# Cached-key probabilities transposed in pairs into a bank of their own, in two attention layers

## The edit

The cached-key transpose moves from ahead of the next scores to the head of the same unit's other transposes. The parts of two units (j = 1 and 2, j = 3 and 4) lie side by side in bank 2 of psB, and ScalarE copies both at once, 256 columns, after the even one. All other transposed probabilities share bank 0 (banks 0 and 1 in turn before), and the keys, queries and context outputs go to bank 1 (bank 2 before). The scores' wait for the spare columns of psA is gone.

```
 def g_uses():
-    order = [(("k", 0, 0), 0, "ad"), (("k", 0, 1), 1, "ad"), (("q", 0), 2, "ad")]
+    order = [(("k", 0, 0), 0, "ad"), (("k", 0, 1), 2, "ad"), (("q", 0), 1, "ad")]
     ...
-            if j:
-                order.append((("pc", h, j), 4 + 2 * ((s + 1) % 2) + 1, "a"))
-            order.append((("p", h, j), s % 2, "a" if j % 2 else "d"))
-        order += [((*key,), 2, "ad") for key in rest(s)]
+            if j and j % 2 == 0:
+                order.append((("pc", h, j // 2 - 1), 2, "a"))
+            order.append((("p", h, j), 0, "a" if j % 2 else "d"))
+        order += [((*key,), 1, "ad") for key in rest(s)]
...
 def scores(u):
     ...
-    if u >= 5 and UNITS_G[u - 5][1]:
-        g_taken(pe, l, "pc", *UNITS_G[u - 5])
...
-def cache_probs_t(u):
-    h, j = UNITS_G[u]
-    if j == 0:
-        return
-    pe.wait_ge(s_p[l], u + 1)
-    pe.wait_ge(s_e[l], min(u + 2, len(UNITS_G)))
-    g_free(pe, l, "pc", h, j)
-    cache = lat_probs(l, j)[1]
-    pe.transpose(g_bank("pc", h, j), probs[u % 3][:, cache:cache + P], ident[:, :]).then_inc(s_t[l], 1)
-
 def probs_t(u):
     ...
     pe.wait_ge(s_p[l], u + 1)
     if j:
         n = len(lat_tiles(l, j))
-        o = lat_probs(l, j)[0]
+        o, cache = lat_probs(l, j)
+        if j % 2:
+            g_free(pe, l, "pc", h, j // 2)
+        at_ = (j - 1) % 2 * P
+        ins = pe.transpose(g_bank("pc", h, (j - 1) // 2)[:, at_:at_ + P], p[:, cache:cache + P], ident[:, :])
+        if j % 2 == 0:
+            ins.then_inc(s_t[l], 1)
     ...
     g_free(pe, l, "p", h, j)
...
 for s in SLOTS:
-    if 0 <= s - 2 < len(UNITS_G):
-        cache_probs_t(s - 2)
     if s + 1 < len(UNITS_G):
         scores(s + 1)
     if 0 <= s - 2 < len(UNITS_G):
         probs_t(s - 2)
...
 def take_probs(u):                                   # ScalarE
     ...
-    if j:
-        take(pt[h % 4][:, CACHE_TILE - 1, (j - 1) * P:j * P], g_bank("pc", h, j), "pc", h, j)
+    if j and j % 2 == 0:
+        take(pt[h % 4][:, CACHE_TILE - 1, (j - 2) * P:j * P], g_bank("pc", h, j // 2 - 1)[:, 0:2 * P],
+             "pc", h, j // 2 - 1)
```

More of the change, by code:

```diff
@@ L404, in g_uses @@
                     h, j = UNITS_G[s - 2]
-                    if j:
-                        order.append((("pc", h, j), 4 + 2 * ((s + 1) % 2) + 1, "a"))
-                    order.append((("p", h, j), s % 2, "a" if j % 2 else "d"))
-                order += [((*key,), 2, "ad") for key in rest(s)]
+                    if j and j % 2 == 0:
+                        order.append((("pc", h, j // 2 - 1), 2, "a"))
+                    order.append((("p", h, j), 0, "a" if j % 2 else "d"))
+                order += [((*key,), 1, "ad") for key in rest(s)]
                 if 0 <= s - 3 < len(UNITS_G):
-                    taken += [("pc", *UNITS_G[s - 3])] * (UNITS_G[s - 3][1] > 0) + [("p", *UNITS_G[s - 3])]
+                    h, j = UNITS_G[s - 3]
+                    if j and j % 2 == 0:
+                        taken.append(("pc", h, j // 2 - 1))
+                    taken.append(("p", h, j))
                 taken += rest(s - 1)
@@ L439, in g_bank @@
         def g_bank(*key):
[L440 to L443, removed]
+            return psB[:, G_USES[key][1], :]
         def g_filled(eng, l, *key):
@@ L704, in pv @@
                     for h in (2 * d, 2 * d + 1):
-                        g_taken(pe, l, "pc", h, NT - 1)
+                        g_taken(pe, l, "pc", h, 1)
                         g_taken(pe, l, "p", h, NT - 1)
```

## The program it belongs to

```
def gqa_attend(q, k, v, sink=None):       # layer 1; 16 heads, 4 key heads, head size 64
    ...
    s = jnp.einsum('bqkgd,blkd->bkgql', qblk, k) * scale
    p = jax.nn.softmax(s, axis=-1)
    return jnp.einsum('bkgql,blkd->bqkgd', p, v)
...
k_all = jnp.concatenate([cache_gqa_k[:, j], k], axis=1)
v_all = jnp.concatenate([cache_gqa_v[:, j], v], axis=1)
os_ = gqa_attend(q, k_all, v_all) @ gqa_w_o[j]
```

## Baseline

| what | before |
|---|---|
| time, median of 3 runs | 3271.68 us (3270.71 to 3272.24) |
| profiled execution: its own time / span of its trace | 3271.68 us / 3269.8 us |
| TensorE matmul busy | 3083.9 us, 94% of the span |
| VectorE busy | 2107.2 us, 64% |
| ScalarE busy | 1071.4 us, 33% |
| GpSimd busy | 403.9 us, 12% |
| mean granted TensorE clock | 0.967 |

### Profiler output for the unedited kernel

The page is one execution under the profiler, slowest core; times in us unless marked ns, Lnnn a source line. Parts: engine busy times, 40 slices in busy tenths (PEclk is TensorE's granted clock), DMA queues, the critical chain, the costliest instruction groups (busy, mean ns, idle before and its releaser), DMA issues.

```text
span 3269.8 us, 54337 instructions
## 1 busy us (share of the span) xinstructions
PE 3083.9 (94%) x21098; PEld 2813.1 (86%) x21098; DVE 2107.2 (64%) x4290; ACT 1071.4 (33%) x2074; POOL 403.9 (12%) x392
## 2 busy tenths in 40 slices
PE   8999999888999999998989899999989888999998
PEld 6899999766599999997865699999987668999998
DVE  7666666567756666656646566666666674766665
ACT  3222222326623222223335432222223563322221
POOL 3000000123310000003237310000012231000000
PEclk9999999889999999999988999999999899999999
DMA  8533323110023332330200223333321002122211
GB/s 336 198 116 128 115 97 113 54 55 1 22 95 129 120 124 91 114 116 31 78 30 6 93 78 116 112 120 117 127 73 52 4 1 91 65 78 77 67 62 45
DMA packets 47188, 289.96 MB, mean 89 GB/s; under 512 B 4945, under 2 KB 11345, under 8 KB 13265
## 3 DMA queue, kind: packets, MB, share of 16 engines
q1 hardware_dynamic: 47058, 288.21, 24.2%
HBM read 283.98 MB, written 4.21 MB: 88 GB/s over the span
## 4 chain that ended last, share of the span: by engine, by line
PE 89%; DVE 6%; ACT 2%; issue 1%; DMA 1%; POOL 0%; SPq 0%; POOLq 0%; DVEq 0%; ACTq 0%
PE psA L1945 39%; PE psB L1945 25%; PE psA L2046 3%; PE psA L2048 3%; PE psA L2047 3%; PE psB L1961 2%; PE psA L779 2%; PE psB L712 2%; PE psB L694 1%; PE psB L837 1%; PE psA L680 1%; DVE top L1671 1%; DVE top L1558 1%; DVE query L1514 1%; DMA m_stage<-w_mod_dram 1%
## 5 line engine op out<-in xcount | busy, mean ns | idle before, releaser
L1945 PE MATMUL psA<-h_hi,w_hi 128*128 128x322 f32 (+1 forms) x2848 | 661.2, 314 | 13.7 <-DVE h_lo L2378 13.7
L1945 PE MATMUL psA<-h_lo,w_hi 128*128 128x322 f32 (+1 forms) x2832 | 657.7, 313 | 0.0
L1945 PE MATMUL psA<-h_hi,w_lo 128*128 128x322 f32 x2816 | 648.4, 311 | 0.0
L2405 DVE SCALAR_TENSOR_TENSOR xT<-psB,mod,xT 128x128 f32<-128x128 f32 x1128 | 425.4, 433 | 249.8 <-PE psB L1945 249.8
L1945 PEld LDWEIGHTS psA<-h_hi,w_hi 128*128 128x128 f32 x2848 | 481.3, 190 | 17.1 <-issue 15.7
L1945 PEld LDWEIGHTS psA<-h_lo,w_hi 128*128 128x128 f32 x2832 | 482.7, 190 | 0.0
L1945 PEld LDWEIGHTS psA<-h_hi,w_lo 128*128 128x128 f32 x2816 | 480.1, 190 | 0.0
L2459 DVE TENSOR_SCALAR conv<-u_raw,vec_sb 128x642 f32<-128x642 f32 x176 | 108.3, 615 | 468.6 <-ACT u_raw L2244 468.6
L2244 ACT ACTIVATE u_raw<-psA 128x644 f32<-128x644 f32 x176 | 124.6, 708 | 741.2 <-PE psA L1945 741.2
L2290 DVE TENSOR_TENSOR w_lo<-w_stage,w_hi 128x512 fp32r<-128x512 f32 x496 | 345.9, 743 | 27.1 <-ACT w_hi L2163 27.0
L1945 PE MATMUL psB<-g_hi,wo_hi 128*128 128x322 f32 x1408 | 335.6, 320 | 23.7 <-DVE g_lo L2480 23.7
(11 more groups left out here) (257 smaller groups left out, 4526.3 us busy)
## 6 DMA issues: line engine op xcount, KB each, us to landing
w_stage<-weights_dram SPq DMA_DIRECT2D x124, 1024.0 KB, 4.9
m_stage<-w_mod_dram SPq DMA_DIRECT2D x96, 1024.0 KB, 8.3
wo_stage<-w_out_dram SPq DMA_DIRECT2D x44, 1024.0 KB, 4.8
yT_dram<-xT SPq DMA_DIRECT2D x8, 322.0 KB, 2.2
xT<-xT_dram SPq DMA_DIRECT2D x1, 1544.0 KB, 9.9
xT<-xT_dram SPq DMA_DIRECT2D x1, 1032.0 KB, 6.4
w_stage<-weights_dram SPq DMA_DIRECT2D x2, 512.0 KB, 17.8
rope_raw<-rope_dram SPq DMA_DIRECT2D x3, 256.0 KB, 2.7
```

The costliest lines, as they stand in the source:

```text
L1945: ins = pe.matmul(o, wp, xp[:, a:b], start=first and n == 0, stop=last and n == 2)
L2405: ins = dve.scalar_tensor_tensor(out=xT[:, d, c:c + w], in0=psB[:, bank, at_:at_ + w], scalar=gate[:, d, i:i + 1], in1=xT[:, d, c:c + w], ...
```

## Measured

The edit cost 1.3% of the run time.

The changed kernel takes 3312.91 us (median of 4 runs, 3310.05 to 3320.26) against 3271.19 us for the kernel before in the same series: a ratio of 1.0128, with a 95% interval of 1.0115 to 1.0141. The profiled execution has a span of 3310.7 us, 40.9 us more than before.

What follows compares the result with a forecast made beforehand. The prediction took attention's steady slots to be bound by a chain of waits through TensorE alone. Bank waits of +21 us and a saving of -10 us gave +11 us, so 3283 us, range 3259 to 3301.

Steps and rivals of the forecast that it cites:

- ScalarE's copy behind an exponential: Latent units in attention: TensorE's transposes wait for ScalarE to copy out the previous unit's bank, 0.33 us in 64 units, +21 us.
- The size of the bank's wait: In layer 1's slot shown, the bank comes free at 803.28, 0.33 us after the present start; 64 units, +21 us.
- a saving of 10 us in the other half: In the other 64 latent units, not following such a ScalarE copy, the 0.15 us stays saved: -10 us.
- the loop that closes through the `probs` buffers: ScalarE's next exponential waits for TensorE's transposes to release its buffer, also without value matmuls; let cancel against scores' earlier start.
- The 19 us of relief: Attention's cached-key transposes joining the row relieve TensorE of about 0.15 us in each of 128 latent units, 19 us in all.
- The rival in the prediction: VectorE and ScalarE keep ahead of TensorE, single bank always free in time; 19 us stay, about 3253 us; chance of faster 0.26.

## Looking back

### Why the prediction got the direction and not the size

The prediction was 3283 us, slower by 11 us, in a range from 3259 to 3301; the measured time is 3312.9 us, slower by 41.7 us than the kernel before in the same series.

**The cause.** Transposed probabilities lost the second of the two banks of PSUM (which holds psA and psB) that they went to in turn, so that TensorE waits until the one bank is copied out. Putting all of them in one bank, with nothing else changed in the kernel before, takes 3320.6 us against 3272.3. Giving layer 3 of the changed kernel two banks again for each of its two kinds of transposes, of cached keys and of the other keys, brings that layer's stage from 162.4 us to 143.5, against 143.3 before the change. For layer 1 no free bank was left to try the same, so there the evidence is the first of these runs: its stage goes from 150.4 to 176.7 us with the single bank alone, and is 169.7 with the change.

**What was right.** The prediction named the single bank, and ScalarE's copy behind an exponential, as what TensorE would wait for, and said that this outweighs the relief of TensorE from transposing the cached keys alone.

**The step that failed: the size of the bank's wait.** It was taken from one slot of the trace before, as 0.33 us in half of the 128 latent units, +21 us, with a saving of 10 us in the other half; for the slots without value matmuls nothing more was added. In the trace after, TensorE waits 0.88 and 0.96 us in two such slots of layer 1. Three things were missed:

- The slot chosen has value matmuls in it, and there TensorE had no wait before. In slots without them it ran ahead, and most of the loss is there. Of the 67 steps from one unit's transposes to the next in a layer, the 32 without value matmuls of a pair of heads grew together by 15.8 us in layer 1 and 13.1 in layer 3. The 35 others grew by 5.3 and 7.2 us.
- The pair of cached-key transposes has a single bank, too, where two took turns before. So units after VectorE's copy, counted as a saving, also wait, for ScalarE's copy of the pair: 8.9 us in layer 1's stage and 9.3 in layer 3's after the change.
- The prediction let the loop that closes through the `probs` buffers, from the exponential through copy and transposes to the next exponential, cancel against the scores' earlier start. With a fourth such buffer in the changed kernel the stages move by only -0.7 and -3.3 us. In a stretch of layer 1 without value matmuls, two units then take 4.19 us, against 4.45 with three buffers and 3.57 in the kernel before. The chain of waits shows another loop there: transposes and next scores in TensorE's own order, then maximum, exponential and ScalarE's copy, and the transposes that wait for it. It has no `probs` buffer in it, so a further one doesn't open it. That it acts the same way in all such stretches is argued from this one.

**The 19 us of relief.** The prediction took 0.15 us off TensorE in each of 128 latent units. The lone transpose held 0.26 us of the chain in a full slot of layer 1, and holds 0.11 us where a unit's five transposes follow each other, as predicted. But it was not in the chain of every unit: before, the lone transposes held 9.3% of the chain of layer 1's stage and 6.7% of that of layer 3's, by estimate 14.0 and 9.6 us, where 0.26 us in each of 128 units would be 33. On layer 3 with both banks restored, the relief bought nothing: 143.5 us against 143.3. In layer 1 the rest of the change gives back 7.0 us of what the single bank costs (176.7 to 169.7); no run says which part of it does.

**The rival in the prediction,** about 3253 us, had the single bank free in time whenever TensorE came to it. The trace after shows the opposite: in layer 3's stage TensorE waits 11.9 us for ScalarE's copies of that bank.

**What stays open.** About 2.5 us of the 40.9 by which the span grew lie outside the two stages. Among the other kernels this part runs from 0.7 us (the second bank given back to layer 3's other probabilities alone) to 8.8 us (the fourth buffer); no run isolates it. How the loss splits between idle time and the slower clock (below) was not separated: of the 19.1 us of layer 3's stage, 9.9 are idle time of TensorE and 9.2 are longer busy time. For layer 1 nothing was restored.

### What to carry to other kernels

Price a lost buffer by the loop that it closes, from the slots in which the engine ran ahead, not by the overlap seen in one slot where that engine was late anyway. Count each kind of data that shares or changes a bank by itself: here the pairs were merged for speed, and lost their turn of banks in doing so. The Trainium skill says in "Perfetto Trace Analysis", section "Matmuls", that independent groups of matmuls should rotate through different PSUM banks, so that copying one out overlaps with the matmuls of the next. This case agrees, with 143.5 us against 162.4 for layer 3's stage with and without the rotation.

### What the runs showed of the hardware beyond that

TensorE's granted clock was lower in layer 3's stage after the change. The windows of that stage, before, after, and with both banks restored (window: us, then busy us of PE, PEld, DVE, ACT and POOL with instructions, granted clock, DMA share, GB/s):

```profile
2560.60:2703.90 143.30, 127.72 (x848) 93.43 (x846) 108.33 (x350) 96.15 (x325) 44.44 (x67) 0.94 0.00 1
```

```profile
2581.00:2743.40 162.40, 136.88 (x841) 99.20 (x839) 108.28 (x351) 95.27 (x295) 44.44 (x67) 0.88 0.00 1
```

```profile
2582.20:2725.70 143.50, 128.39 (x846) 94.34 (x846) 107.70 (x350) 95.10 (x295) 44.68 (x67) 0.94 0.00 1
```

The same matmuls are busy for 9.2 us longer after the change (136.88 against 127.72), and TensorE is idle for 25.5 us in place of 15.6. The clock has two levels, 1.2 and 2.4 GHz, shown as 0.50 and 1.00. The kernel before held 1.00 from 2587.5 us to the end of its stage. The changed one falls to 0.50 and comes back five times after 2595, as here:

```profile
2612.50:2625.00 12.50, 10.21 (x72) 7.52 (x70) 8.63 (x30) 7.98 (x26) 3.21 (x6) 1.00 0.00 1
2625.00:2637.50 12.50, 11.16 (x56) 7.75 (x57) 7.76 (x24) 6.46 (x20) 3.52 (x5) 0.73 0.01 2
2637.50:2650.00 12.50, 9.78 (x71) 7.22 (x69) 9.54 (x31) 8.92 (x28) 3.94 (x6) 1.00 0.00 0
```

This fall comes while TensorE waits for ScalarE's copy of a pair, 1.71 us until 2625.98. Near the end four value matmuls are seen at the lower level, in the timeline after the change:

```profile
2733.01 1.98 PE L705 MATMUL psB<-pt,v_cache 128*64 128x512 f32 x4
```

At the higher level four such matmuls took 1.08 us, in the same layer before the change. The Trainium skill describes in "TensorE: Matmul & The Clock Gate", section "A second HAM failure mode: psum-queue depth-cycling", a kernel whose TensorE idles briefly and often between groups of matmuls and whose clock goes back and forth for it. The changed kernel agrees with that in direction, 0.88 against 0.94. With the single bank alone in the kernel before, TensorE is idle for longer in that stage, 162.9 - 130.5 = 32.4 us, at a granted clock of 0.93:

```profile
2585.60:2748.50 162.90, 130.54 (x841) 95.75 (x839) 108.48 (x351) 97.24 (x325) 44.44 (x67) 0.93 0.00 1
```

So idle time by itself does not account for the lower clock; what made it fall in the changed kernel stays open. The clock isn't the main cause of the loss either: in that run the stage is as long, 162.9 us against 162.4, at nearly the clock of before.
